# Softmax denominators summed on GpSimd instead of TensorE, and more buffers in the output stage, in an eight-core MoBA and short-convolution decoder layer

## The chip, the cores and the metric

The kernel runs on the 8 NeuronCores of one Trainium2 chip. Each core computes one of the 8 batch elements with the same program; no core talks to another. The metric is the device time in microseconds (us) of the slowest core. The page and every trace answer below are those of core 5, the slowest core of the profiled execution.

## What is computed

For one batch element of 4096 tokens and 1024 channels (8 heads of 128), the part that matters here is block-sparse causal attention. Keys lie in 16 blocks of 256. A query attends to its own block and to the 3 best fully-past blocks:

```python
lg_own = einsum(qc, k_own) + bias; lg_own = where(dist_own >= 0, lg_own, -inf)
lg_sel = einsum(qc, k_sel) + bias; lg_sel = where(selc < own, lg_sel, -inf)
p = softmax(concatenate([lg_sel, lg_own]), axis=-1)
attn = einsum(p_sel, v_sel) + einsum(p_own, v_own)
...
y_attn = (attn * silu(g_attn)) @ w_o_attn
y_conv = (short_conv(cb, cc, cx, conv_w) * silu(g_conv)) @ w_o_conv
merged = sigmoid(m_attn) * y_attn + sigmoid(m_conv) * y_conv
out = rmsnorm(x + gate * (merged @ w_out), final_g)
```

## The kernel before

Names: PE is TensorE, DVE is VectorE, ACT is ScalarE, POOL is GpSimd, SP is SyncE. Every engine runs its own list of instructions in the order in which the Python code appends them (`P.op`, `P.dma`); a helper adds a semaphore wait wherever an instruction reads or overwrites what another engine, or a transfer, has touched. On ACT, DVE and POOL an instruction also waits for an earlier one of its own engine when it reads or overwrites that one's result.

The stages, one after another, are: adaLN and the normalised input (hT), eight heads of attention, eight channel blocks of the gated convolution, the merge of both branches, and the output stage. Barriers stand between them, but not between heads.

**One head.** PE makes the transposed Q, K and gate (L398) and V (L423), then block scores; DVE picks the third-best score and turns what lies below it into a mask (L451, L454). The attention follows. It doesn't gather blocks: for each query block `qb` of 256 queries it visits all key blocks `jb` from 0 to `qb`, and adds a large negative number to the blocks not chosen. That is 136 steps a head (`steps`), 16 of them with `jb == qb`. In step i:

- `qk(i)`: PE multiplies K by Q into a bank of 512 columns, two matmuls of 256 columns (L468), and for past blocks adds the mask with two more (L473). For `jb >= qb - 1` DVE adds the position bias (L479) and ACT takes the exponential (L482); for the other blocks ACT does it straight from PSUM (L485). The result is `Pt[i % 4]`, 512 columns of bf16: two key halves by 256 queries. The score banks rotate by three, the `Pt` buffers by four.
- `pv(i)`, two steps later (`LAG = 2`): for each half PE multiplies V by Pt into bank `on` (L495), and a matrix of ones by Pt into bank `od` (L499), which gives the column sums, the softmax denominator, on all partitions.
- after the last step of a query block, DVE takes the reciprocal of the denominator (L505), multiplies (L507), and multiplies by the gate (L509). `on` and `od` are two banks each, by the parity of `qb`.

At a head's start POOL issues four weight loads for the next head (L262) and SP the bias table of this head; at its end SP stores the head's result (L519).

**Output stage.** For each of 32 tiles of 128 tokens: SP loads the x tile (L662), PE makes 16 matmuls of 512 columns (L667), DVE adds x (L671), ACT squares and sums (L674) and takes the root, DVE takes a reciprocal and scales (L681), SP stores the tile (L684). SP's order is load of tile tt, store of tile tt, load of tile tt+1, and so on. All buffers are two deep.

Of the kernel before, what the change touches and what calls it, by code (L numbers as in the profile page):

```python
# [7 lines left out]
F32 = mybir.dt.float32  # L8
# [166 lines left out]
def build_program(S, stop_after=None):  # L175
# [29 lines left out]
    with st:  # L205
# [165 lines left out]
        tq = [AR.alloc(256, F32) for _ in range(2)]  # L371
        P.op("pool", lambda e: e.memset(MnT, 0.0), writes=["MnT"])
# [8 lines left out]
        for h in range(H):  # L381
# [106 lines left out]

            def pv(i):
                qb, jb = steps[i]  # L490
                on, od = 3 + qb % 2, 5 + qb % 2
                for kt in range(2):
# [5 lines left out]
                        reads=[("V", jb // 2), ("Pt", i % 4)], writes=[bk(on)], signal=False)  # L498
                    P.op("pe", lambda e, kt=kt, i=i, od=od, first=first, last=last: e.matmul(  # L499
                        bank(od, 0, 256), lhsT=onesb[:], rhs=Pt[i % 4][:, kt * 256:(kt + 1) * 256],  # L500
                        start=first, stop=last),
                        reads=["onesb", ("Pt", i % 4)], writes=[bk(od)], signal=(kt == 1))
                if jb == qb:
                    r_, t_ = rec[qb % 2], tq[qb % 2]
                    P.op("dve", lambda e, od=od, r_=r_: e.reciprocal(out=r_, in_=bank(od, 0, 256)),  # L505
                         reads=[bk(od)], writes=[("rec", qb % 2)])
                    P.op("dve", lambda e, on=on, r_=r_, t_=t_: e.tensor_tensor(out=t_, in0=bank(on, 0, 256), in1=r_, op=ALU.mult),  # L507
                         reads=[bk(on), ("rec", qb % 2)], writes=[("tq", qb % 2)])
                    P.op("dve", lambda e, qb=qb, t_=t_, h=h: e.tensor_tensor(out=aGh[h % 2][:, qb * 256:(qb + 1) * 256], in0=t_,  # L509
                                                                        in1=GT[:, qb * 256:(qb + 1) * 256], op=ALU.mult),  # L510
                         reads=[("tq", qb % 2), ("GT", qb // 2)], writes=[("aGh", h % 2)])
# [148 lines left out]
        for tt in range(NT):  # L660
            k2 = tt % 2
            P.dma("sp", lambda e, tt=tt, k2=k2: e.dma_start(out=xt2[k2], in_=x[tt * 128:(tt + 1) * 128, :]), f"xt2{k2}",  # L662
                  writes=[("xt2", k2)])
            for half in range(2):
                bb = 4 + 2 * k2 + half
                for kc in range(8):
# [7 lines left out]
            P.op("act", lambda e, k2=k2, tt=tt: e.activation(out=junk2, in_=rb[k2], func=AF.Square, accum_out=ss2[:, tt:tt + 1]),  # L674
                 reads=[("rb", k2)], writes=[("ss2", tt), "junk2"])
# [80 lines left out]
```

How the kernel before makes its waits and increments, by code:

```python
            def body(eng):  # L135
                for rec in recs:
                    for semkey, val in rec["waits"]:
                        eng.wait_ge(sems[semkey], val)
                    if rec["fn"] is None:
                        continue
                    ins = rec["fn"](eng)
                    if rec["dma"] is not None:
                        ins.then_inc(sems[("dma", rec["dma"][0])], rec["dma"][1])
                    elif rec["signal"]:
                        ins.then_inc(sems[("eng", ename)], 1)
```

## Time and profile before

| what | value |
|---|---|
| time before, median of 2 runs | 3367.69 us (3295.82 to 3439.56) |
| device time of the profiled execution | 3089.91 us |
| its span on core 5, the slowest | 3088.2 us (all cores 3064.5 to 3088.2) |
| mean granted TensorE clock of core 5 | 0.937 |
| PE, DVE, ACT, POOL busy share | 86%, 37%, 36%, 4% |
| POOL instructions that are busy | 161 |

In the profile, busy time of PE counts matmuls that overlap, so the spacing of their starts says more than the time of one. L numbers are lines of the kernel before. An arrow in a row of groups points from inputs to outputs leftwards (out<-in); the time that an engine sat idle is put down to what ended the wait.

### The profile page before, as it was taken

The page shows a single profiled execution, that of the slowest core. Times are in us where ns is not written, and L with a number is a line of the kernel's source. Part 1 is how long each engine was busy: PE and PEld are TensorE (multiplying, and loading weights), DVE is VectorE, ACT ScalarE, POOL GpSimd, SP SyncE. Part 2 cuts the span into 40 slices and gives each one's busy share as a digit, 9 for nine tenths or more (in the row PEclk, how much of TensorE's full clock was granted, in tenths as well). Part 3 has the DMA queues.
Part 4 walks back from the last instruction along what each step waited for, and adds up shares of the span by engine and source line. Part 5 has one row for each costly group of instructions (what it writes and reads, how often), then busy time and mean ns, then how long its engine had stood idle before and what let it go on. Part 6 is the DMA issues. An engine that isn't in the chain of part 4 may idle for free.

```text
span 3088.2 us, 52314 instructions; the slowest of 8 cores (3064.5 to 3088.2 us)
## 1 busy us (share of the span) xinstructions
PE 2647.4 (86%) x19856; PEld 1899.4 (62%) x19856; DVE 1129.8 (37%) x1776; ACT 1112.4 (36%) x1918; POOL 126.4 (4%) x161
## 2 busy tenths in 40 slices
PE   7548998989989889899898989999959999975563
PEld 7525866858668576686775854444438888852221
DVE  0124415334153252432524435555523333332222
ACT  0233744637537366373663731111101111111111
POOL 1230000000000000000000000000020000000000
PEclk9969999999989999999999999999979999988766
DMA  5540010010100100001000012112072111113322
GB/s 157 151 119 11 2 28 8 19 18 2 28 8 1 35 1 26 11 2 35 1 22 1 1 28 55 28 31 52 14 140 52 42 29 42 42 62 109 120 99 101
DMA packets 66932, 133.94 MB, mean 43 GB/s; under 512 B 4864, under 2 KB 37632, under 8 KB 63360
## 3 DMA queue, kind: packets, MB, share of 16 engines
q1 hardware_dynamic: 52864, 105.43, 10.5%
q0 software_dynamic: 13824, 25.17, 5.3%
q8 instruction: 164, 2.69, 0.3%
q14 instruction: 80, 0.66, 0.1%
HBM read 122.20 MB, written 33.55 MB: 50 GB/s over the span
## 4 chain that ended last, share of the span: by engine, by line
PE 72%; DVE 9%; DMA 9%; ACT 5%; issue 3%; POOL 1%; SPq 1%; DVEq 0%; ACTq 0%; POOLq 0%
PE psum L544 14%; PE psum L615 14%; PE psum L398 11%; PE psum L495 7%; PE psum L499 6%; PE psum L468 6%; PE psum L473 6%; DMA arena<-x 6%; PE psum L423 4%; DVE psum L479 3%; PE psum L300 3%; ACT arena L482 2%; DMA arena<-wall 1%; DVE arena L681 1%; DVE arena L505 1%
## 5 line engine op out<-in xcount | busy, mean ns | idle before, releaser
L485 ACT ACTIVATE arena<-psum,small 128x512 bf16<-128x512 f32 x840 | 575.1, 687 | 131.7 <-PE psum L473 120.5
L495 PE MATMUL psum<-arena 128*128 128x256 bf16 x2176 | 542.1, 276 | 89.5 <-ACT arena L482 86.2
L499 PE MATMUL psum<-arena,onesb 128*128 128x256 bf16 x2176 | 542.6, 276 | 0.0
L468 PE MATMUL psum<-arena 128*128 128x256 bf16 x2176 | 529.7, 277 | 0.0
L473 PE MATMUL psum<-arena,Emat 128*128 128x256 bf16 x1920 | 478.6, 276 | 2.8 <-DVE arena L454 2.8
L544 PE MATMUL psum<-hT,wring 128*128 128x512 bf16 x2048 | 444.5, 380 | 7.6 <-DMA aGd<-arena 7.6
L544 PEld LDWEIGHTS psum<-hT,wring 128*128 128x128 bf16 x2048 | 200.9, 98 | 251.0 <-issue 10.9
L398 PE MATMUL psum<-hT,wring 128*128 128x512 bf16 x1536 | 334.3, 380 | 6.9 <-issue 6.9
L495 PEld LDWEIGHTS psum<-arena 128*128 128x128 bf16 x2176 | 214.8, 99 | 151.3 <-issue 125.5
L505 DVE RECIPROCAL arena<-psum 128x256 f32<-128x256 f32 x128 | 224.9, 1757 | 218.5 <-PE psum L499 216.4
L667 PE MATMUL psum<-arena,hT 128*128 128x512 bf16 x512 | 176.9, 523 | 130.1 <-DVE arena L671 116.3
L479 DVE TENSOR_TENSOR psum<-psum,arena 128x512 f32<-128x512 f32 x248 | 166.2, 697 | 332.1 <-PE psum L473 331.6
L615 PE MATMUL psum<-arena 128*128 128x256 bf16 x2048 | 247.9, 274 | 31.3 <-DMA arena<-wall 21.4
L398 PEld LDWEIGHTS psum<-hT,wring 128*128 128x128 bf16 x1536 | 150.6, 98 | 187.7 <-issue 9.0
L615 PE MATMUL psum<-hT,arena 128*128 128x256 bf16 x2048 | 247.8, 274 | 5.4 <-DMA arena<-wall 5.1
L615 PEld LDWEIGHTS psum<-arena 128*128 128x128 bf16 x2048 | 200.5, 98 | 59.1 <-issue 35.1
L468 PEld LDWEIGHTS psum<-arena 128*128 128x128 bf16 x2176 | 215.5, 99 | 29.5 <-issue 1.7
L499 PEld LDWEIGHTS psum<-arena,onesb 128*128 128x128 bf16 x2176 | 214.7, 99 | 25.5
L615 PEld LDWEIGHTS psum<-hT,arena 128*128 128x128 bf16 x2048 | 200.6, 98 | 32.3 <-issue 8.3
L482 ACT ACTIVATE arena<-psum 128x512 bf16<-128x512 f32 x248 | 146.3, 597 | 190.7 <-DVE psum L479 179.8
L620 ACT ACTIVATE arena<-psum 128x512 f32<-128x512 f32 x128 | 76.4, 597 | 382.9 <-PE psum L615 382.9
L667 PEld LDWEIGHTS psum<-arena,hT 128*128 128x128 bf16 x512 | 62.9, 127 | 243.9 <-issue 226.3
(82 smaller groups left out, 1933.5 us busy)
## 6 DMA issues: line engine op xcount, KB each, us to landing
arena<-x SPq DMA_DIRECT2D x64, 512.0 KB, 4.9
wring<-wall POOLq DMA_DIRECT2D x64, 256.0 KB, 4.5
out<-arena SPq DMA_DIRECT2D x32, 512.0 KB, 2.9
arena<-wada SPq DMA_DIRECT2D x6, 2048.0 KB, 8.9
aGd<-arena SPq DMA_DIRECT2D x8, 1024.0 KB, 4.7
cGd<-arena SPq DMA_DIRECT2D x8, 1024.0 KB, 4.4
arena<-aGd SPq DMA_DIRECT2D x16, 512.0 KB, 4.1
arena<-cGd SPq DMA_DIRECT2D x16, 512.0 KB, 5.3
```

The lines of the kernel that those rows point to most:

```text
L398: P.op("pe", lambda e, b=b, kc=kc, tc=tc, w_=w_: e.matmul(bank(b), lhsT=w_[:, kc * 128:(kc + 1) * 128], rhs=hT3[:, kc, tc * 512:(tc + 1) * ...
L468: P.op("pe", lambda e, kt=kt, qb=qb, jb=jb, sbk=sbk: e.matmul(bank(sbk, kt * 256, (kt + 1) * 256), lhsT=KT[:, jb * 256 + kt * 128:jb * 256 ...
L473: P.op("pe", lambda e, kt=kt, qb=qb, jb=jb, sbk=sbk: e.matmul(bank(sbk, kt * 256, (kt + 1) * 256), lhsT=Emat3[:, jb, :], rhs=MnT[:, qb * 2 ...
L479: P.op("dve", lambda e, sbk=sbk, off=off, bts=bts: e.tensor_tensor(out=bank(sbk), in0=bank(sbk), in1=bts[:, off:off + 512], op=ALU.add), r ...
L482: P.op("act", lambda e, sbk=sbk, i=i: e.activation(out=Pt[i % 4], in_=bank(sbk), func=AF.Exp), reads=[bk(sbk)], writes=[("Pt", i % 4)])
L485: P.op("act", lambda e, sbk=sbk, i=i, h=h: e.activation(out=Pt[i % 4], in_=bank(sbk), func=AF.Exp, bias=c31s[:, h:h + 1]), reads=[bk(sbk), ...
L495: P.op("pe", lambda e, kt=kt, jb=jb, i=i, on=on, first=first, last=last: e.matmul(bank(on, 0, 256), lhsT=V3[:, jb * 2 + kt, :], rhs=Pt[i % ...
L499: P.op("pe", lambda e, kt=kt, i=i, od=od, first=first, last=last: e.matmul(bank(od, 0, 256), lhsT=onesb[:], rhs=Pt[i % 4][:, kt * 256:(kt ...
L505: P.op("dve", lambda e, od=od, r_=r_: e.reciprocal(out=r_, in_=bank(od, 0, 256)), reads=[bk(od)], writes=[("rec", qb % 2)])
L544: P.op("pe", lambda e, wi=wi, w_=w_, kc=kc, tc=tc: e.matmul(bank(wi + 4 * (tc % 2)), lhsT=w_[:, kc * 128:(kc + 1) * 128], rhs=hT3[:, kc, t ...
L615: P.op("pe", lambda e, bb=bb, off=off, w_=w_, kc=kc, rhs=rhs: e.matmul(bank(bb, off, off + 256), lhsT=w_[:, kc * 128:(kc + 1) * 128], rhs=rhs,
L667: P.op("pe", lambda e, bb=bb, kc=kc, tt=tt, half=half: e.matmul(bank(bb), lhsT=hT3[:, kc, tt * 128:(tt + 1) * 128], rhs=Wg3[:, kc, half * ...
```

## The change

It has two parts.

**Denominators.** The matmuls with the ones matrix leave `pv`. In their place POOL keeps a running sum in f32, `accP` (512 columns, two of them by the parity of `qb`): the first step of a query block copies Pt, each other step adds Pt. After the last step POOL folds the two halves (`accF`, 256 columns), rounds the sum to bf16 (`dhi`) and takes what the rounding lost (`dlo`). A new function `finalize(qb)` sums both over the partitions with two matmuls with the ones matrix, and then has the same three DVE instructions as before. It stands on PE's list one step later than the query block's last `pv`, behind the next step's `qk` and `pv`. `Pt[i % 4]` now has two readers, PE and POOL.

**Output stage.** `xt2` and `ot` become four deep, `rb` three, and the PSUM banks rotate over all four pairs instead of two. The order of the instructions on each engine, and on SP, is as it was.

```diff
@@ -369,6 +369,10 @@
         aGh = [AR.alloc(S, BF16) for _ in range(2)]
         rec = [AR.alloc(256, F32) for _ in range(2)]
         tq = [AR.alloc(256, F32) for _ in range(2)]
+        accP = [AR.alloc(512, F32) for _ in range(2)]
+        accF = [AR.alloc(256, F32) for _ in range(2)]
+        dhi = [AR.alloc(256, BF16) for _ in range(2)]
+        dlo = [AR.alloc(256, BF16) for _ in range(2)]
...
@@ -486,6 +490,22 @@
                                                                      bias=c31s[:, h:h + 1]),
                          reads=[bk(sbk), "c31s"], writes=[("Pt", i % 4)])
 
+                a2 = qb % 2
+                if jb == 0:
+                    P.op("pool", lambda e, i=i, a2=a2: e.tensor_copy(out=accP[a2], in_=Pt[i % 4]),
+                         reads=[("Pt", i % 4)], writes=[("acc", a2)])
+                else:
+                    P.op("pool", lambda e, i=i, a2=a2: e.tensor_tensor(out=accP[a2], in0=accP[a2], in1=Pt[i % 4], op=ALU.add),
+                         reads=[("Pt", i % 4), ("acc", a2)], writes=[("acc", a2)])
+                if jb == qb:
+                    P.op("pool", lambda e, a2=a2: e.tensor_tensor(out=accF[a2], in0=accP[a2][:, 0:256], in1=accP[a2][:, 256:512],
+                                                                  op=ALU.add),
+                         reads=[("acc", a2)], writes=[("accF", a2)])
+                    P.op("pool", lambda e, a2=a2: e.tensor_copy(out=dhi[a2], in_=accF[a2]),
+                         reads=[("accF", a2)], writes=[("dhi", a2)])
+                    P.op("pool", lambda e, a2=a2: e.tensor_tensor(out=dlo[a2], in0=accF[a2], in1=dhi[a2], op=ALU.subtract),
+                         reads=[("accF", a2), ("dhi", a2)], writes=[("dlo", a2)])
+
             def pv(i):
                 qb, jb = steps[i]
                 on, od = 3 + qb % 2, 5 + qb % 2
@@ -495,27 +515,37 @@
                     P.op("pe", lambda e, kt=kt, jb=jb, i=i, on=on, first=first, last=last: e.matmul(
                         bank(on, 0, 256), lhsT=V3[:, jb * 2 + kt, :], rhs=Pt[i % 4][:, kt * 256:(kt + 1) * 256],
                         start=first, stop=last),
-                        reads=[("V", jb // 2), ("Pt", i % 4)], writes=[bk(on)], signal=False)
-                    P.op("pe", lambda e, kt=kt, i=i, od=od, first=first, last=last: e.matmul(
-                        bank(od, 0, 256), lhsT=onesb[:], rhs=Pt[i % 4][:, kt * 256:(kt + 1) * 256],
-                        start=first, stop=last),
-                        reads=["onesb", ("Pt", i % 4)], writes=[bk(od)], signal=(kt == 1))
-                if jb == qb:
-                    r_, t_ = rec[qb % 2], tq[qb % 2]
-                    P.op("dve", lambda e, od=od, r_=r_: e.reciprocal(out=r_, in_=bank(od, 0, 256)),
-                         reads=[bk(od)], writes=[("rec", qb % 2)])
-                    P.op("dve", lambda e, on=on, r_=r_, t_=t_: e.tensor_tensor(out=t_, in0=bank(on, 0, 256), in1=r_, op=ALU.mult),
-                         reads=[bk(on), ("rec", qb % 2)], writes=[("tq", qb % 2)])
-                    P.op("dve", lambda e, qb=qb, t_=t_, h=h: e.tensor_tensor(out=aGh[h % 2][:, qb * 256:(qb + 1) * 256], in0=t_,
+                        reads=[("V", jb // 2), ("Pt", i % 4)], writes=[bk(on)], signal=(kt == 1))
+
+            def finalize(qb):
+                on, od = 3 + qb % 2, 5 + qb % 2
+                a2 = qb % 2
+                P.op("pe", lambda e, od=od, a2=a2: e.matmul(bank(od, 0, 256), lhsT=onesb[:], rhs=dhi[a2], start=True, stop=False),
+                     reads=["onesb", ("dhi", a2)], writes=[bk(od)], signal=False)
+                P.op("pe", lambda e, od=od, a2=a2: e.matmul(bank(od, 0, 256), lhsT=onesb[:], rhs=dlo[a2], start=False, stop=True),
+                     reads=["onesb", ("dlo", a2)], writes=[bk(od)], signal=True)
...
             n = len(steps)
+            pend = []
             for i in range(n + LAG):
                 if i < n:
                     qk(i)
                 if i - LAG >= 0:
                     pv(i - LAG)
+                    while pend and pend[0][1] <= i:
+                        finalize(pend.pop(0)[0])
+                    if steps[i - LAG][1] == steps[i - LAG][0]:
+                        pend.append((steps[i - LAG][0], i + 1))
+            for qb_, _ in pend:
+                finalize(qb_)
...
-        xt2 = [AR.alloc(1024, F32) for _ in range(2)]
-        rb = [AR.alloc(1024, F32) for _ in range(2)]
-        ot = [AR.alloc(1024, F32) for _ in range(2)]
+        xt2 = [AR.alloc(1024, F32) for _ in range(4)]
+        rb = [AR.alloc(1024, F32) for _ in range(3)]
+        ot = [AR.alloc(1024, F32) for _ in range(4)]
...
         for tt in range(NT):
-            k2 = tt % 2
-            P.dma("sp", lambda e, tt=tt, k2=k2: e.dma_start(out=xt2[k2], in_=x[tt * 128:(tt + 1) * 128, :]), f"xt2{k2}",
-                  writes=[("xt2", k2)])
+            k4 = tt % 4
+            k3 = tt % 3
+            P.dma("sp", lambda e, tt=tt, k4=k4: e.dma_start(out=xt2[k4], in_=x[tt * 128:(tt + 1) * 128, :]), f"xt2{k4}",
+                  writes=[("xt2", k4)])
             for half in range(2):
-                bb = 4 + 2 * k2 + half
+                bb = 2 * k4 + half
                 for kc in range(8):
                     P.op("pe", lambda e, bb=bb, kc=kc, tt=tt, half=half: e.matmul(
                         bank(bb), lhsT=hT3[:, kc, tt * 128:(tt + 1) * 128], rhs=Wg3[:, kc, half * 512:(half + 1) * 512],
                         start=(kc == 0), stop=(kc == 7)),
-                        reads=["Wg"], writes=[bk(bb)], signal=(kc == 7 and half == 1))
-            P.op("dve", lambda e, k2=k2: e.tensor_tensor(out=rb[k2], in0=psum[:, (4 + 2 * k2) * 512:(4 + 2 * k2) * 512 + 1024],
-                                                         in1=xt2[k2], op=ALU.add),
-                 reads=[bk(4 + 2 * k2), bk(5 + 2 * k2), ("xt2", k2)], writes=[("rb", k2)])
...
-            P.op("dve", lambda e, k2=k2, tt=tt: e.scalar_tensor_tensor(out=ot[k2], in0=rb[k2], scalar=rstd2[:, tt:tt + 1], in1=fgb[:],
...
-                 reads=[("rb", k2), ("rstd2", tt), "fgb"], writes=[("ot", k2)])
-            P.dma("sp", lambda e, tt=tt, k2=k2: e.dma_start(out=out[tt * 128:(tt + 1) * 128, :], in_=ot[k2]), f"out{k2}",
-                  reads=[("ot", k2)], writes=[("out", tt)])
+                 reads=[("rb", k3), ("rstd2", tt), "fgb"], writes=[("ot", k4)])
+            P.dma("sp", lambda e, tt=tt, k4=k4: e.dma_start(out=out[tt * 128:(tt + 1) * 128, :], in_=ot[k4]), f"out{k4}",
+                  reads=[("ot", k4)], writes=[("out", tt)])
```

## Rows read from the trace of the kernel before

**Rows 1.** The page: busy time, share of the span and instructions of each engine.

```profile
PE 2647.4 (86%) x19856; PEld 1899.4 (62%) x19856; DVE 1129.8 (37%) x1776; ACT 1112.4 (36%) x1918; POOL 126.4 (4%) x161
```

**Rows 2.** The page: costliest groups in the attention (busy us, mean ns, idle before).

```profile
L485 ACT ACTIVATE arena<-psum,small 128x512 bf16<-128x512 f32 x840 | 575.1, 687 | 131.7 <-PE psum L473 120.5
L495 PE MATMUL psum<-arena 128*128 128x256 bf16 x2176 | 542.1, 276 | 89.5 <-ACT arena L482 86.2
L499 PE MATMUL psum<-arena,onesb 128*128 128x256 bf16 x2176 | 542.6, 276 | 0.0
```

**Rows 3.** Timeline of SP's issues: start us, duration us, line; stores of two heads' results.

```profile
1604.68 0.33 SPq L519 DMA_DIRECT2D aGd<-arena  x1
...
1802.58 0.33 SPq L519 DMA_DIRECT2D aGd<-arena  x1
```

**Rows 4.** Timeline of PE in head 6: first matmuls, a plain step, the next projection.

```profile
1468.97 0.82 PE L468 MATMUL psum<-arena 128*128 128x256 bf16 x3
...
1583.23 0.27 PE L473 MATMUL psum<-arena,Emat 128*128 128x256 bf16 x1
...
1584.10 0.27 PE L473 MATMUL psum<-arena,Emat 128*128 128x256 bf16 x1
...
1601.52 4.70 PE L398 MATMUL psum<-hT,wring 128*128 128x512 bf16 x21
```

**Rows 5.** Timeline of ACT in head 6: two exponentials back to back, one that waits.

```profile
1586.75 1.41 ACT L485 ACTIVATE arena<-psum,small 128x512 bf16<-128x512 f32 x2
1588.35 0.69 ACT L485 ACTIVATE arena<-psum,small 128x512 bf16<-128x512 f32 x1 [0.19 <-PE psum L473]
```

**Rows 6.** Groups of POOL's instructions by form: busy us, mean ns, idle before.

```profile
L339 POOL TENSOR_SCALAR arena<-arena,stat 128x1024 bf16<-128x1024 f32 x32 | 35.2, 1117 | 157.9 <-DVE stat L335 157.9
L262 POOL DMA_DIRECT2D wring<-wall x64 | 34.0, 535 | 1550.8 <-PE psum L398 1036.7 <-PE psum L544 319.9 <-PE psum L423 193.1
L627 POOL COPY hT<-arena 128x2048 bf16<-128x2048 bf16 x16 | 30.3, 1893 | 440.5 <-DVE arena L624 440.5
...
L284 POOL TENSOR_SCALAR_AFFINE_SELECT pmask<-pmask 128x512 f32<-128x512 f32 x1 | 0.9, 876 | 0.1
```

**Rows 7.** Timeline of POOL: an instruction, and the next, which waits for its result.

```profile
8.66 0.53 POOL L282 MEMSET pmask<- 128x512 f32 x1
9.32 0.88 POOL L284 TENSOR_SCALAR_AFFINE_SELECT pmask<-pmask 128x512 f32<-128x512 f32 x1
```

**Rows 8.** Timeline of ACT at the start of head 6's attention.

```profile
1470.78 1.28 ACT L482 ACT_TABLE_LOAD   x1 [25.14 <-DVE psum L479]
1472.08 1.08 ACT L482 ACTIVATE arena<-psum 128x512 bf16<-128x512 f32 x2
```

**Rows 9.** Timeline of PE in head 6, two matmuls after a wait of 2 us.

```profile
1481.95 0.42 PE L499 MATMUL psum<-arena,onesb 128*128 128x256 bf16 x1
1482.16 0.42 PE L468 MATMUL psum<-arena 128*128 128x256 bf16 x1
```

**Rows 10.** Groups of DVE's instructions for one query block, by form.

```profile
L505 DVE RECIPROCAL arena<-psum 128x256 f32<-128x256 f32 x128 | 224.9, 1757 | 218.5 <-PE psum L499 216.4
...
L509 DVE TENSOR_TENSOR arena<-arena 128x256 bf16<-128x256 f32 x128 | 54.5, 426 | 18.5 <-DVE arena L507 11.7 <-ACT arena L485 0.2
```

**Rows 11.** Timeline of SP's issues in the output stage: a store, load, store.

```profile
2855.79 0.34 SPq L684 DMA_DIRECT2D out<-arena  x1
2856.22 0.38 SPq L662 DMA_DIRECT2D arena<-x  x1
2865.10 0.34 SPq L684 DMA_DIRECT2D out<-arena  x1
```

**Rows 12.** Timeline of DVE in the output stage, the same tile as in rows 11.

```profile
2860.45 1.23 DVE L671 TENSOR_TENSOR arena<-psum,arena 128x1024 f32<-128x1024 f32 x1 [4.73 <-DMA arena<-x]
...
2863.74 1.28 DVE L681 SCALAR_TENSOR_TENSOR arena<-arena,stat,fgb 128x1024 f32<-128x1024 f32 x1 [0.17 <-DVE stat L679]
```

**Rows 13.** Busy time in a stretch of the output stage (us, engines, PEclk, DMA share, GB/s).

```profile
2800.00:3060.00 260.00, 152.62 (x429) 53.58 (x428) 72.17 (x81) 39.01 (x81) 0.00 (x0) 0.73 0.33 110
```

More of the change, by code:

```diff
@@ new lines, in finalize @@
+            def finalize(qb):
[5 more added lines that the diff above has]
+                     reads=["onesb", ("dlo", a2)], writes=[bk(od)], signal=True)
+                r_, t_ = rec[qb % 2], tq[qb % 2]
+                P.op("dve", lambda e, od=od, r_=r_: e.reciprocal(out=r_, in_=bank(od, 0, 256)),
+                     reads=[bk(od)], writes=[("rec", qb % 2)])
+                P.op("dve", lambda e, on=on, r_=r_, t_=t_: e.tensor_tensor(out=t_, in0=bank(on, 0, 256), in1=r_, op=ALU.mult),
+                     reads=[bk(on), ("rec", qb % 2)], writes=[("tq", qb % 2)])
+                P.op("dve", lambda e, qb=qb, t_=t_, h=h: e.tensor_tensor(out=aGh[h % 2][:, qb * 256:(qb + 1) * 256], in0=t_,
@@ L510, in pv @@
                                                                         in1=GT[:, qb * 256:(qb + 1) * 256], op=ALU.mult),
-                         reads=[("tq", qb % 2), ("GT", qb // 2)], writes=[("aGh", h % 2)])
+                     reads=[("tq", qb % 2), ("GT", qb // 2)], writes=[("aGh", h % 2)])
             n = len(steps)
+            pend = []
             for i in range(n + LAG):
@@ L669, in build_program @@
                         start=(kc == 0), stop=(kc == 7)),
-                        reads=["Wg"], writes=[bk(bb)], signal=(kc == 7 and half == 1))
-            P.op("dve", lambda e, k2=k2: e.tensor_tensor(out=rb[k2], in0=psum[:, (4 + 2 * k2) * 512:(4 + 2 * k2) * 512 + 1024],
-                                                         in1=xt2[k2], op=ALU.add),
-                 reads=[bk(4 + 2 * k2), bk(5 + 2 * k2), ("xt2", k2)], writes=[("rb", k2)])
-            P.op("act", lambda e, k2=k2, tt=tt: e.activation(out=junk2, in_=rb[k2], func=AF.Square, accum_out=ss2[:, tt:tt + 1]),
-                 reads=[("rb", k2)], writes=[("ss2", tt), "junk2"])
+                        reads=["Wg", "gbc"], writes=[bk(bb)], signal=(kc == 7 and half == 1))
+            P.op("dve", lambda e, k4=k4, k3=k3: e.tensor_tensor(out=rb[k3], in0=psum[:, (2 * k4) * 512:(2 * k4) * 512 + 1024],
+                                                         in1=xt2[k4], op=ALU.add),
+                 reads=[bk(2 * k4), bk(2 * k4 + 1), ("xt2", k4)], writes=[("rb", k3)])
+            P.op("act", lambda e, k3=k3, tt=tt: e.activation(out=junk2, in_=rb[k3], func=AF.Square, accum_out=ss2[:, tt:tt + 1]),
+                 reads=[("rb", k3)], writes=[("ss2", tt), "junk2"])
             P.op("act", lambda e, tt=tt: e.activation(out=sq2[:, tt:tt + 1], in_=ss2[:, tt:tt + 1], func=AF.Sqrt, bias=epsc,
@@ L680, in build_program @@
                  reads=[("sq2", tt)], writes=[("rstd2", tt)])
[L681 removed]
+            P.op("dve", lambda e, k3=k3, k4=k4, tt=tt: e.scalar_tensor_tensor(out=ot[k4], in0=rb[k3], scalar=rstd2[:, tt:tt + 1], in1=fgb[:],
                                                                        op0=ALU.mult, op1=ALU.mult),
[L683 to L685 removed]
+                 reads=[("rb", k3), ("rstd2", tt), "fgb"], writes=[("ot", k4)])
+            P.dma("sp", lambda e, tt=tt, k4=k4: e.dma_start(out=out[tt * 128:(tt + 1) * 128, :], in_=ot[k4]), f"out{k4}",
+                  reads=[("ot", k4)], writes=[("out", tt)])
             out_keys.append(("out", tt))
```

## The prediction

> **What bounds the kernel now.** I read the page first, for who is busy: TensorE 86% of the span, GpSimd (POOL) 4% with 161 instructions [rows 1]. Then the costliest groups, to see which stage carries the time: the exponentials and the matmuls of the attention lead, and the ones-matrix matmuls (L499) alone are 2176 instructions [rows 2]. They never wait (0.0 idle), so what they cost is their place on TensorE's list. Then the timelines, for the pace of one head. The result stores of two consecutive heads lie 1802.58 - 1604.68 = 197.9 us apart [rows 3]. Of that the attention of head 6 takes, from its first matmul to the first of the next projection, 1601.52 - 1468.97 = 132.6 us [rows 4]. It is the only part of a head that the change touches. A plain step (8 matmuls) repeats after 1584.10 - 1583.23 = 0.87 us, 0.109 us a matmul [rows 4]. ScalarE needs 0.71 us for one of two exponentials back to back, and in a plain step sits idle 0.19 us for TensorE's mask matmul [rows 5]. So TensorE paces the plain steps, with ScalarE 0.16 us behind it, and POOL does nothing.
>
> **Removed from TensorE.** Two of 8 matmuls in a plain step, two of 6 in the 16 steps with `jb == qb`; two come back per query block. 6 x 0.109 = 0.65 us would be left, less than ScalarE's 0.71. With POOL free of charge a step would take 0.71, and 120 x 0.16 x 8 heads = 154 us would go, somewhat more or less at the ends of query blocks. That is what the change can win at most here.
>
> **Added to POOL.** Per head 136 steps with one instruction each (16 copies of Pt to f32, 120 additions of 512 columns), and 16 times a fold, a copy to bf16 and a subtraction, each of 256 columns. All work on one running sum, so each waits for the one before. The trace has no two-input operation on POOL, so I bound it from POOL's own rows [rows 6]:
>
> - below: an addition costs what one input costs, L339 at 1117 ns for 1024 columns, so 0.56 us for 512;
> - between: the select over 512 f32 columns, 0.88 us;
> - above: the two inputs are taken one after the other, 2 x 0.56 = 1.12 us.
>
> I take 1.12. The select reads one input and is already over the one-input rate, so this engine pays for what it does per element, and an addition needs twice the reads. To each comes the gap to a dependent next instruction: 9.32 - (8.66 + 0.53) = 0.13 us [rows 7]. One-input rates are 0.92 (L627, bf16) to 1.09 ns a column (L339), so a copy of 512 is 0.52, of 256 is 0.28.
>
> By head: 120 x (1.12 + 0.13) = 150.0; 16 x (0.52 + 0.13) = 10.4; fold, copy, subtraction (0.56 + 0.13) + (0.28 + 0.13) + (0.56 + 0.13) = 1.79, x 16 = 28.6. POOL is occupied 189 us a head, where the whole attention takes 132.6 today.
>
> **Does anything cover it?** No. The exponential of step i+4 writes the Pt that POOL's addition of step i reads, so ScalarE, and TensorE behind it, can be at most four steps ahead of POOL. `finalize` stands on TensorE's in-order list: the next `qk` and `pv` are queued behind its wait for `dlo`. Only three exponentials can then be ready, which keep POOL fed (3 x 1.25 us) while TensorE resumes; POOL doesn't starve, it is the pace. And the last `finalize` of a head stands ahead of the next head's projections, so no POOL work slides under those 65 us.
>
> POOL starts after the first exponential: the table load starts 1.8 us after the first matmul, and with two exponentials in 1.08 the first ends at about 1472.68, 3.7 us in [rows 4, 8]. Two ones matmuls at the end are 0.3 us. Attention of a head: 3.7 + 189.0 + 0.3 = 193.0 us, 60.4 more than 132.6. Eight heads: +483 us.
>
> The Trainium skill (GPSIMD Engine Reference, section Performance versus the Vector engine) gives a two-input f32 addition of 2048 elements as 4497 ns. An estimate from it is 1.12 us for 512; by it the sum would be the same 483 us. The trace before has no row for it.
>
> **What moves at no cost.** The reciprocal and its two products (1.76 + 0.43 + 0.43 us [rows 10]) come a step later; a query block of POOL time covers them, 2.4 us for a block of one step and more beyond (the first blocks may lose a microsecond or two). POOL's four weight loads for the next head, 0.54 us each [rows 6], now queue behind the previous head's additions, but come at the head's start, ahead of a projection of 65 us in which POOL is idle; the data is wanted a whole head later. SP's stores and loads keep their order.
>
> **Output stage.** The buffers don't help. The load of tile tt+1 stands on SP's list behind the store of tile tt, and that is unchanged: the load is issued 0.43 us after the store (2855.79, 2856.22), then the next store comes at 2865.10, 9.31 us after the last [rows 11]. In between the chain is: load to DVE's addition 2860.45, DVE idle 4.73 us for it; root and square; scaling from 2863.74 to 2865.02 [rows 12]. It closes on itself through SP, whatever the number of buffers. TensorE, at 16 matmuls in 5.3 to 6 us a tile, is covered by this chain and will only run further ahead. Cost and gain 0; if the loads did run ahead, TensorE's pace would allow some 32 x (9.3 - 5.5) = 120 us of gain.
>
> **TensorE's clock.** In the attention TensorE will be busy 0.65 of each 1.25 us. In the output stage, where it is busy 152.6 of 260 us, the granted clock is 0.73, between 1.2 and 2.4 GHz [rows 13]; after a wait of 2 us in head 6 matmuls lie 0.21 us apart instead of 0.109 [rows 9]. At the low level a plain step is 6 x 0.213 = 1.28 us, 0.03 above POOL's. If it were low throughout, at most 120 x 0.03 x 8 = 29 us; a head's total of 120 x 1.28 + 16 x 0.85 + 16 x 0.43 = 174 us stays under POOL's 189. I take 0.
>
> **The sum.** 3089.9 + 483 = 3573 us against the profiled execution. The runs' median (3367.7) is 278 us above that execution, and no view says where. If the next runs lie as the profile, 3573. If they exceed it as these do (a factor 1.090), but not in the attention, where POOL now sets the pace, it is 0.090 x (3089.9 - 8 x 132.6) = 183 more: 3756. I take the middle, 3660.
>
> **Rivals.**
>
> - *A, the forecast* (chance 0.66): POOL at the two-input price paces the attention.
> - *B, POOL at the middle price* of 0.88 us: additions 120 x 1.01 = 120.7, copies 10.4, the three at the end 1.55 x 16 = 24.7, and 4.0 around: 159.8 a head, +27.2 x 8 = +218: 3308 against the profile, about 3400 by the same middle. For it: the select's row is the only other f32 operation over 512 columns. Against it: it has one input. 0.12.
> - *C, the other side: POOL keeps up*, an addition at 0.56 us. 120 x 0.69 + 10.4 + 16 x 1.23 + 4.0 = 116.9 a head, -15.7 x 8 = -126 us: 2964 against the profile, some 3050 with the same 92. It decides at the price a of an addition for which 136 a + 26.3 = 132.6 - 14.4, a = 0.68 us. For it: copies run near 1 ns a column. Against: nothing shows two operands at the speed of one. 0.06; a further 0.04 for a price near 0.68 that leaves the time within 2%.
> - *D, VectorE and POOL get in each other's way*. Once per query block VectorE's product with the gate (L509) has both inputs in SBUF, 0.43 us [rows 10], while POOL reads SBUF all the time. If POOL stands still for it, 16 x 0.43 x 8 = 55 us on top: 3715. In the trace POOL never works beside L509, so nothing shows it. 0.12. The Trainium skill (SBUF — State Buffer, section Who interferes with whom) says that a VectorE instruction with two SBUF inputs contends with a GpSimd instruction that reads SBUF, and that the second to start is blocked; this speaks against the change, by this size.
> - *E, the output stage does get faster* by its 120 us: only together with A, so 3540 and still slower; the order on SP's list excludes it but for a chance that counts within A.
>
> **Range and chances.** Low end 3400: B at its middle. High end 3850: A with the full 183, D's 55 and the clock's 29 (3840). What lies outside is C and what is near the break-even, and additions dearer than 1.12. This kernel's measurement can tell about 2% from no change. Faster by over 2%: C, 0.06. Within 2%: 0.04. Slower: A, B and D, 0.90. For A alone the range is 3550 to 3780.
>
> **What would show it.** In the profile after: POOL busy some 1400 us with 1.1 us an addition and about 1.25 from start to start; a head's pitch near 258 us; PE and ACT in the attention waiting for POOL, the exponentials (L482, L485) above all; a granted clock under the 0.937 of now; the output stage still 9.3 us a tile, DVE waiting for x. Wrong at once would be: additions under 0.68 us; exponentials waiting for PE as before; or loads of x that are issued ahead of stores.

## The result and the profile after

The changed kernel takes 3735.6 us, median of 11 runs, against a median of 3202.9 us over 10 runs of the kernel before. In some executions the cores of one die have a lower granted TensorE clock and take some per cent longer: they are in these two medians but in no ratio, and without them the kernel before takes 3083 to 3110 us. The ratio is 1.205 (95% interval 1.200 to 1.210): the change makes the kernel slower by a fifth.

The profiled execution of the changed kernel has a span of 3915.8 us at a mean granted clock of 0.80 (before: 3088.2 us at 0.937). I take from it only what the clock doesn't touch. For the lengths of the stages I use the profile of `denom_only` below, which has the same attention, a span of 3728.4 us and a clock of 0.86. L numbers are lines of the kernel that each profile belongs to.

The page of the changed kernel: busy time by engine, POOL's slices (the busy share of each fortieth of the span, in tenths), and its costliest group.

```profile
PE 2937.9 (75%) x17936; PEld 1860.6 (48%) x17936; DVE 1132.3 (29%) x1776; ACT 1114.3 (28%) x1918; POOL 1536.2 (39%) x1633
...
POOL 0318828728738648558368368200001000000000
...
L498 POOL TENSOR_TENSOR arena<-arena 128x512 f32<-128x512 f32 x960 | 1109.8, 1156 | 173.5 <-ACT arena L486 38.0
```

POOL has gone from 126 to 1536 us [rows 1]. Its slices read 8 inside each attention; in the lower ones between lie the projections. The timeline of POOL in `denom_only`, one query block of ten steps: a copy, nine additions, then fold, copy to bf16 and subtraction.

```profile
2312.12 0.61 POOL L495 CAST arena<-arena 128x512 f32<-128x512 bf16 x1
2312.87 11.60 POOL L498 TENSOR_TENSOR arena<-arena 128x512 f32<-128x512 f32 x9
2324.62 0.72 POOL L501 TENSOR_TENSOR arena<-arena 128x256 f32<-128x256 f32 x1
2325.53 0.40 POOL L504 CAST arena<-arena 128x256 bf16<-128x256 f32 x1 [0.19 <-POOL arena L501]
2326.07 0.67 POOL L506 TENSOR_TENSOR arena<-arena 128x256 bf16<-128x256 f32 x1
2326.68 0.61 POOL L495 CAST arena<-arena 128x512 f32<-128x512 bf16 x1
```

In this block POOL waits for no other engine; between instructions that depend on each other lie gaps of 0.13 to 0.2 us. An addition takes 1.16 us (the mean of all), and nine of them take 2324.62 - 2312.87 = 11.75 us, 1.31 from start to start. A step was 0.87 us on TensorE [rows 4]. Where TensorE stands still shows in the waits of the same kernel (us in total, times, longest):

```profile
PE psum L523 <- POOL arena L504: 378.8, 121, 5.5
```

L523 is the first matmul of `finalize`. All but 7 of the 128 query blocks end with TensorE waiting for POOL, 3.1 us on average. The length of one attention, in TensorE's timeline of `denom_only`: the last head's projections begin, its attention begins, its last `finalize`.

```profile
2164.57 1.87 PE L402 MATMUL psum<-hT,wring 128*128 128x512 bf16 x4
...
2231.51 0.73 PE L472 MATMUL psum<-arena 128*128 128x256 bf16 x3
...
2441.25 0.37 PE L525 MATMUL psum<-arena,onesb 128*128 128x256 bf16 x1 [0.44 <-POOL arena L506]
```

The attention ends near 2441.4, shortly after this last matmul has started: 2441.4 - 2231.5 = 209.9 us, against 132.6 [rows 4]. (The other seven heads of `denom_only` give 209.7 to 210.3.) It is 77.3 us more, 618 us for eight heads. The projection part is 2231.51 - 2164.57 = 66.9 us against 197.9 - 132.6 = 65.3. These two are 631 of the 640 us between the spans 3728.4 and 3088.2.

The output stage is where it was. SP's timeline in the changed kernel, to be read against [rows 11]:

```profile
3708.54 0.34 SPq L715 DMA_DIRECT2D out<-arena  x1
3708.97 0.38 SPq L693 DMA_DIRECT2D arena<-x  x1
3717.79 0.34 SPq L715 DMA_DIRECT2D out<-arena  x1
```

9.25 us from store to store, the load still 0.43 us behind the store.

### The profile page after: what moved, and what is told of

Read it like the earlier page. It is cut to its first block, busy times and chain, and to the rows that moved or that the text cites. A ratio compares the mean times of both kernels' runs of the same rounds, so it can differ in the third digit from the quotient of the medians.

```text
span 3915.8 us, 53842 instructions; the slowest of 8 cores (3770.0 to 3915.8 us)
## 1 busy us (share of the span) xinstructions
PE 2937.9 (75%) x17936; PEld 1860.6 (48%) x17936; DVE 1132.3 (29%) x1776; ACT 1114.3 (28%) x1918; POOL 1536.2 (39%) x1633
## 4 chain that ended last, share of the span: by engine, by line
PE 45%; POOL 31%; DMA 7%; issue 7%; DVE 6%; ACT 3%; POOLq 1%; SPq 0%; DVEq 0%; ACTq 0%
POOL arena L498 24%; PE psum L574 13%; PE psum L645 13%; PE psum L402 10%; DMA arena<-x 4%; PE psum L427 3%; POOL arena L501 2%; PE psum L300 2%; POOL arena L504 1%; POOL arena L506 1%; POOL arena L495 1%; DMA arena<-wall 1%; DVE arena L712 1%; DVE arena L702 1%; DVE arena L528 1%
## 5 line engine op out<-in xcount | busy, mean ns | idle before, releaser
L498 POOL TENSOR_TENSOR arena<-arena 128x512 f32<-128x512 f32 x960 | 1109.8, 1156 | 173.5 <-ACT arena L486 38.0
L489 ACT ACTIVATE arena<-psum,small 128x512 bf16<-128x512 f32 x840 | 570.8, 688 | 637.2 <-PE psum L477 472.6
L472 PE MATMUL psum<-arena 128*128 128x256 bf16 x2176 | 649.8, 325 | 0.0
L515 PE MATMUL psum<-arena 128*128 128x256 bf16 x2176 | 500.1, 318 | 191.9 <-ACT arena L486 125.1
L477 PE MATMUL psum<-arena,Emat 128*128 128x256 bf16 x1920 | 589.8, 325 | 2.9 <-DVE arena L458 2.9
L574 PE MATMUL psum<-hT,wring 128*128 128x512 bf16 x2048 | 529.8, 432 | 9.3 <-DMA aGd<-arena 9.3
L402 PE MATMUL psum<-hT,wring 128*128 128x512 bf16 x1536 | 380.1, 416 | 6.9 <-issue 6.9
L515 PEld LDWEIGHTS psum<-arena 128*128 128x128 bf16 x2176 | 221.7, 113 | 336.0 <-issue 281.6
L523 PE MATMUL psum<-arena,onesb 128*128 128x256 bf16 x128 | 44.0, 344 | 373.6 <-POOL arena L504 373.6
L495 POOL CAST arena<-arena 128x512 f32<-128x512 bf16 x128 | 78.0, 609 | 595.7 <-ACT arena L486 595.7
L645 PE MATMUL psum<-arena 128*128 128x256 bf16 x2048 | 286.1, 301 | 28.6 <-DMA arena<-wall 20.2
L645 PE MATMUL psum<-hT,arena 128*128 128x256 bf16 x2048 | 285.4, 301 | 4.3 <-DMA arena<-wall 4.1
L472 PEld LDWEIGHTS psum<-arena 128*128 128x128 bf16 x2176 | 248.6, 115 | 63.3 <-issue 1.8
L483 DVE TENSOR_TENSOR psum<-psum,arena 128x512 f32<-128x512 f32 x248 | 164.2, 693 | 324.5 <-PE psum L477 317.2
L477 PEld LDWEIGHTS psum<-arena,Emat 128*128 128x128 bf16 x1920 | 224.5, 117 | 64.5 <-issue 6.1
L645 PEld LDWEIGHTS psum<-arena 128*128 128x128 bf16 x2048 | 218.7, 107 | 75.0 <-issue 32.5
L657 POOL COPY hT<-arena 128x2048 bf16<-128x2048 bf16 x16 | 30.3, 1893 | 511.3 <-DVE arena L654 511.3
```

The costliest lines, as they stand in the source:

```text
L402: P.op("pe", lambda e, b=b, kc=kc, tc=tc, w_=w_: e.matmul(bank(b), lhsT=w_[:, kc * 128:(kc + 1) * 128], rhs=hT3[:, kc, tc * 512:(tc + 1) * ...
L472: P.op("pe", lambda e, kt=kt, qb=qb, jb=jb, sbk=sbk: e.matmul(bank(sbk, kt * 256, (kt + 1) * 256), lhsT=KT[:, jb * 256 + kt * 128:jb * 256 ...
L477: P.op("pe", lambda e, kt=kt, qb=qb, jb=jb, sbk=sbk: e.matmul(bank(sbk, kt * 256, (kt + 1) * 256), lhsT=Emat3[:, jb, :], rhs=MnT[:, qb * 2 ...
L483: P.op("dve", lambda e, sbk=sbk, off=off, bts=bts: e.tensor_tensor(out=bank(sbk), in0=bank(sbk), in1=bts[:, off:off + 512], op=ALU.add), r ...
L489: P.op("act", lambda e, sbk=sbk, i=i, h=h: e.activation(out=Pt[i % 4], in_=bank(sbk), func=AF.Exp, bias=c31s[:, h:h + 1]), reads=[bk(sbk), ...
L498: P.op("pool", lambda e, i=i, a2=a2: e.tensor_tensor(out=accP[a2], in0=accP[a2], in1=Pt[i % 4], op=ALU.add), reads=[("Pt", i % 4), ("acc", ...
```

## The experiments

My theory: the occupancy of POOL's in-order list is the pace of the attention, and the output stage's buffers do nothing because SP's order closes the chain. The rivals: TensorE's lower clock, the latency of the loop through four Pt buffers, contention with VectorE, and an output stage that gains something.

### denom_only: the denominators without the new output stage

The edit is against the changed kernel; `rb`, `ot` and the PSUM banks go back to two as well.

```diff
-        xt2 = [AR.alloc(1024, F32) for _ in range(4)]
+        xt2 = [AR.alloc(1024, F32) for _ in range(2)]
...
```

> The changed attention with the output stage of the kernel before. If the output stage's buffers are worth nothing (its chain closes through SP), the time is that of the changed kernel, about 1.205 times before (3715 to 3740 us), and the profile has a tile pitch of 9.3 us in the output stage and about 210 us for the attention of a head. If the buffers bring something that the attention's loss hides, this kernel is slower than the changed one by that much, some 30 to 120 us. If TensorE's clock in the attention sets part of the pace, the attention of a head lies above POOL's own occupancy (207 us) by more than 5 us.

Measured: ratio 1.2067 (1.2045 to 1.2089), 3720.6 us. The whole loss is in the attention. Busy time in the last head's attention (us; PE, PEld, DVE, ACT, POOL, then the granted clock), first here, then in the changed kernel's own profile:

```profile
2234.00:2441.00 207.00, 129.22 (x807) 87.58 (x807) 57.99 (x74) 89.21 (x137) 176.17 (x184) 0.78 0.00 1
```

```profile
2264.56:2474.60 210.04, 135.40 (x817) 91.65 (x816) 60.04 (x78) 90.16 (x137) 176.29 (x184) 0.74 0.00 1
```

The attention is 209.9 us at a mean clock of 0.78 and 210.0 us at 0.74: the lower TensorE clock didn't lengthen it. POOL is busy 176 us in both.

### output_only: the output stage's buffers alone

The edit is against the kernel before; `rb`, `ot` and the banks follow as in the change.

```diff
-        xt2 = [AR.alloc(1024, F32) for _ in range(2)]
+        xt2 = [AR.alloc(1024, F32) for _ in range(4)]
...
```

> The kernel before with the deeper buffers of the output stage alone. Chain through SP: same time, ratio 0.998 to 1.002, pitch 9.3 us a tile. Rival, buffers let TensorE or the loads run ahead with effect: ratio 0.96 to 0.99.

Measured: ratio 1.0009 (0.9991 to 1.0027). Nothing gained, nothing lost. The tile pitch is 9.36 us here (stores at 2855.24 and 2864.60).

### output_prefetch: the same, and the order on SP's list changed

```diff
...
+        for t_ in range(3):
+            load_x(t_)
         for tt in range(NT):
-            P.dma("sp", ... x[tt * 128:(tt + 1) * 128, :] ..., writes=[("xt2", k4)])
+            if tt + 3 < NT:
+                load_x(tt + 3)
```

> As output_only, and the load of x for tile tt+3 is put on SP's list ahead of the store of tile tt. If the order on SP's list was what held the stage, the tile falls from 9.3 us to the next bound: TensorE's 16 matmuls, 3.5 us at the high clock, 5.5 in the mixed state of now, or the chain DVE, ACT, DVE of one tile, some 5.5 us, because DVE's list takes the tiles one after the other. So 32 x (9.3 - 5.5) = about 120 us less, ratio 0.955 to 0.97. If the order was not the cause, ratio 1.00.

Measured: ratio 0.9512 (0.9489 to 0.9535), 2936.4 us, 150 less than before. SP's timeline, then VectorE's, then TensorE's, and the busy time in a stretch of the stage:

```profile
2847.48 0.34 SPq L692 DMA_DIRECT2D out<-arena  x1
2847.91 0.39 SPq L662 DMA_DIRECT2D arena<-x  x1
2851.97 0.34 SPq L692 DMA_DIRECT2D out<-arena  x1
```

```profile
2842.84 1.22 DVE L679 TENSOR_TENSOR arena<-psum,arena 128x1024 f32<-128x1024 f32 x1
2845.78 0.16 DVE L687 RECIPROCAL stat<-stat 128x1 f32<-128x1 f32 x1 [1.73 <-ACT stat L684]
2846.12 1.28 DVE L689 SCALAR_TENSOR_TENSOR arena<-arena,stat,fgb 128x1024 f32<-128x1024 f32 x1 [0.17 <-DVE stat L687]
2847.32 1.22 DVE L679 TENSOR_TENSOR arena<-psum,arena 128x1024 f32<-128x1024 f32 x1
```

```profile
2848.69 3.61 PE L675 MATMUL psum<-arena,hT 128*128 128x512 bf16 x16 [0.87 <-DVE arena L679]
```

```profile
2780.00:2900.00 120.00, 102.83 (x458) 44.16 (x466) 67.37 (x80) 40.25 (x82) 0.00 (x0) 1.00 0.69 225
```

A tile is 4.49 us, and 32 x (9.31 - 4.49) = 154 us. DVE no longer waits for x, as it did for 4.73 us a tile [rows 12]. The next bound is its own order: it adds, waits 1.73 us for ACT's square and root, scales, and only then adds the next tile. TensorE's 16 matmuls take 3.61 us there, at a granted clock of 1.00 (2780 to 2900 us) instead of 0.73 [rows 13]. So 5.5 us a tile was too high on both counts: the slow matmuls were a result of the stall, and the chain of DVE, ACT and DVE, 5.5 us by this expectation, is 4.49.

### eight_pt: the changed kernel with eight Pt buffers

```diff
-        Pt = [AR.alloc(512, BF16) for _ in range(4)]
+        Pt = [AR.alloc(512, BF16) for _ in range(8)]
```

> The changed kernel with eight Pt buffers in place of four. ACT's exponentials wait for POOL to free Pt in the changed kernel. If POOL's occupancy is the pace, four or eight buffers make no difference: attention of a head 208 to 211 us, time within 0.3% of the changed kernel. If the loop exponential, addition, buffer free was the pace (a latency), the attention falls to the 0.71 us of ACT a step, towards 140 us a head.

Measured: 3719.9 us in the profiled run, span 3718.3; the head pitch (from one head's store to the next) is 2433.27 - 2156.62 = 276.7 us against 276.9 in `denom_only`. The waits move, TensorE's at `finalize` from 378.8 to 484.0 us, and the time stays. So it is not the latency of the buffer loop.

### half_columns: half of each addition

The denominator misses half of its terms, so that the price of the addition changes and nothing else.

```diff
-  e.tensor_tensor(out=accP[a2], in0=accP[a2], in1=Pt[i % 4], op=ALU.add)
+  e.tensor_tensor(out=accP[a2][:, 0:256], in0=accP[a2][:, 0:256], in1=Pt[i % 4][:, 0:256], op=ALU.add)
```

> The changed kernel with POOL's running addition over 256 of the 512 columns only; the other half of each later step is left out of the denominator. Everything else stands. The changed kernel's L506 and L501 (256 columns) took 0.67 and 0.72 us, so an addition should take about 0.65 plus the gap of 0.13. If POOL's occupancy is the pace, a head's attention falls from 210 to 120 x 0.78 + 16 x (0.74 + 2.2) + 4 = about 145 us and the time to about 3200 us. If TensorE's low clock was the pace, its 6 x 0.21 us a step stay, the attention stays above 174 us, and the time above 3430.

Measured, in a single run: 3336.6 us, a head's pitch 2053.72 - 1822.92 = 230.8 us, the projection part 66.8, so an attention of 164.0, 46 less. The pace follows the price of the addition, and the attention lies under the 174 us that a TensorE at the low level would need: that rival falls. But it is 19 us over the forecast of 145. The group in POOL's list:

```profile
L498 POOL TENSOR_TENSOR arena<-arena 128x256 f32<-128x256 f32 x960 | 645.4, 672 | 265.0 <-ACT arena L486 92.2 <-ACT arena L489 63.4 <-POOL arena L498 0.7
```

An addition is 0.67 us, and POOL now waits 92.2 + 63.4 us for exponentials, 19 us a head, which is the whole excess. At that price POOL is no longer the only pace. Most of this waiting lies before the last two additions of a query block: the handovers at the ends of the blocks are not covered any more.

### two_sums: additions that don't depend on the one before

```diff
-        accP = [AR.alloc(512, F32) for _ in range(2)]
+        accP = [AR.alloc(512, F32) for _ in range(4)]
...
+                a4 = 2 * a2 + jb % 2
...
```

Even and odd key blocks have sums of their own: the first two steps of a query block are copies, the later ones add, and one addition more (L503) joins the two sums at its end.

> The changed kernel with two running sums per query block, for even and odd key blocks, added at its end: an addition doesn't depend on the one just before it. It splits the price of a step, 1.28 us from start to start, into the work and the wait for the own result. If the gap of 0.13 us is that wait, additions lie 1.15 us or less apart: 105 x 1.15 + 15 x 1.28 + 31 x 0.74 + 16 x 2.2 + 4 = 202 us a head, 8 x 8 = 64 us less than the changed kernel. If it isn't, 216 us a head, 50 us more.

Measured, in a single run: 3751.3 us, no gain; the attention of a head is 210 to 213 us. The timeline of POOL, from a block of 14 steps (two copies and the first of its twelve additions stand ahead), and the group of L503 (busy us, mean ns of one):

```profile
1840.13 12.44 POOL L499 TENSOR_TENSOR arena<-arena 128x512 f32<-128x512 f32 x11 [0.24 <-ACT arena L489]
1852.72 1.26 POOL L503 TENSOR_TENSOR arena<-arena 128x512 f32<-128x512 f32 x1
```

```profile
L503 POOL TENSOR_TENSOR arena<-arena 128x512 f32<-128x512 f32 x120 | 151.3, 1261 | 17.2
```

Eleven independent additions take 12.44 us: (12.44 - 1.15) / 10 = 1.13 from start to start instead of 1.31. So 0.18 us of a step is the wait for the own result. But L503 costs 1.40 us with its gap in each block, so that additions, copies and L503 together, without waits, take 158 us a head instead of 168. And POOL now waits 74.6 + 21.2 us for exponentials, 12 us a head where it was 4.7. These waits give the gain back; the expectation of 202 us had L503 in it and left them out.

### sum_on_dve: the sums on VectorE

```diff
-                    P.op("pool", lambda e, ...: e.tensor_tensor(out=accP[a2], in0=accP[a2], in1=Pt[i % 4], op=ALU.add),
+                    P.op("dve", lambda e, ...: e.tensor_tensor(out=accP[a2], in0=accP[a2], in1=Pt[i % 4], op=ALU.add),
```

> The changed kernel with all the new sums on VectorE instead of POOL. VectorE's rows have 0.69 us for 512 columns of two inputs, 0.43 for 256, and it is already busy 60 us a head there. If an in-order engine's occupancy is the pace, whichever it is: 60 + 120 x (0.69 + 0.1) + 16 x (0.5 + 0.1 + 1.5) = about 190 us a head, 3560 us in all: less than with POOL, still more than before. If the loss were special to POOL, the attention would come near 115 to 132 us a head.

Measured, in a single run: 3742.9 us. An addition is 0.69 us there, as expected, and still nothing is won. Busy time in 210 us of the last head (PE, PEld, DVE, ACT, POOL, clock), and the largest wait on VectorE in that kernel:

```profile
2245.00:2455.00 210.00, 136.10 (x810) 87.76 (x808) 161.98 (x259) 88.38 (x137) 0.00 (x0) 0.74 0.00 1
```

```profile
ACT arena L486 <- DVE psum L483: 588.5, 197, 6.1
```

VectorE is busy 162 of 210 us, not all of it. The position bias of a step (L483) must be added before its exponential, and it now stands behind sums that wait for earlier exponentials (VectorE waits 218.8 us for them before its additions); ScalarE waits 588 us for it, against 179.8 in the kernel before. Two engines with in-order lists that feed each other wait in turn. My sum of occupancies (190 us) left that out. So a loss of this size doesn't need POOL, and here a cheaper addition on a busier engine bought nothing.

### ones_last_only: what the removal is worth

```diff
+                    if jb == qb:
                         P.op("pe", lambda e, ...: e.matmul(bank(od, 0, 256), lhsT=onesb[:], rhs=Pt[i % 4]..., 
```

> The kernel before with the matmuls of the ones matrix left out but for the last step of each query block, so the denominator misses the other steps, and nothing on POOL in their place. It gives what the removal would be worth if the sums cost nothing: by the prediction 0.16 us in each of 120 steps a head, 154 us, ratio 0.950. pairs_prefetch, which took half of them away and won nothing, speaks for less: if the steps at the ends of query blocks and a lower TensorE clock in the first blocks eat it, 20 to 100 us, ratio 0.97 to 0.99. The late query blocks should then have steps of 0.71 to 0.73 us, and the first ones be no shorter than before.

Measured: ratio 0.9533 (0.9514 to 0.9551), 2941 us, 143 less than before. Over the eight stores the head pitch is (1660.56 - 398.15) / 7 = 180.3 us, and (1802.58 - 414.25) / 7 = 198.3 before: 18.0 less, 144 us in all. The prediction's 154 was nearly right, and the doubt in this expectation was not.

### pairs_prefetch and late_pairs_prefetch: POOL does only what it can hide

Both have `output_prefetch` in them, and eight Pt buffers. POOL adds the two Pt of a pair of key blocks into bf16, and the ones matmuls run once a pair, two steps after the pair's last `pv`. The second does so only in query blocks 8 to 15; in blocks 0 to 7 it has the ones matmuls in each step, but also two steps later than before. The line of the second (`pairs_prefetch` has it without `and qb >= 8`):

```diff
+                if jb % 2 == 1 and qb >= 8:
...
+                    P.op("pool", lambda e, ...: e.tensor_tensor(out=Ps[ip % 4], in0=Pt[(i - 1) % 8], in1=Pt[i % 8], op=ALU.add),
```

> The kernel before with two edits: loads of x three tiles ahead of the stores, as in output_prefetch, and POOL adding only the two Pt of a pair of key blocks, into bf16, eight Pt buffers, the matmuls with ones on the pair's sum two steps after the pair's last pv. POOL has 64 additions of about 1.2 us a head, 77 us, under the 132 of the attention, so it isn't the pace; TensorE loses 128 matmuls of 0.109 us a head, 14 us, down to 0.765 us a step, still above ScalarE's 0.71. So 14 x 8 = 112 us less than output_prefetch: about 2830 us, ratio 0.917. If the removed matmuls are covered by other waits at the ends of query blocks, half of it or nothing: 2880 to 2936. If POOL's pair sum comes too late for its matmul, more than 2936.

> As pairs_prefetch, with the pair sums only in query blocks 8 to 15; blocks 0 to 7 take the matmuls with ones in each step, as in the kernel before. In pairs_prefetch a block of 12 to 15 came 1.1 to 1.75 us sooner than before and blocks 4 to 7 came later by 7.6 us together, at a lower granted clock. If these two were the whole balance, the late blocks' 8 us a head are won and nothing is lost: 8 x 8 = 65 us less than output_prefetch, about 2870 us, ratio 0.930. If the gain of the late blocks depends on what the early ones do, no change against output_prefetch: 2936, ratio 0.951.

Measured: the profiled run of `pairs_prefetch` took 2939.6 us, within 0.2% of `output_prefetch`. Its attention was no shorter than before: the pitch is 1803.90 - 1605.64 = 198.3 us. Busy time in three stretches of one attention, first of the kernel before, then of `pairs_prefetch`:

```profile
1470.00:1500.00 30.00, 20.27 (x161) 16.06 (x162) 19.79 (x27) 14.76 (x24) 0.00 (x0) 0.93 0.00 1
1500.00:1530.00 30.00, 29.32 (x264) 25.22 (x263) 15.85 (x20) 21.91 (x34) 0.00 (x0) 1.00 0.01 1
1530.00:1560.00 30.00, 29.66 (x272) 26.15 (x270) 11.38 (x15) 22.15 (x34) 0.00 (x0) 1.00 0.01 2
```

```profile
1470.00:1500.00 30.00, 20.53 (x126) 14.21 (x126) 19.36 (x23) 12.81 (x20) 9.21 (x8) 0.78 0.00 1
1500.00:1530.00 30.00, 23.16 (x192) 19.15 (x190) 15.02 (x20) 18.02 (x29) 13.91 (x13) 0.94 0.01 1
1530.00:1560.00 30.00, 28.82 (x261) 25.02 (x259) 15.98 (x18) 23.98 (x39) 21.29 (x19) 1.00 0.01 2
```

The first 60 us hold 318 matmuls instead of 425 (some are left out by design), and ScalarE does 49 instructions instead of 58: the short blocks fall behind, at a granted clock of 0.78 and 0.94 instead of 0.93 and 1.00. In the third stretch ScalarE does 39 instead of 34. VectorE's reciprocals, one at the end of each query block, show this other half; the last two of head 6 before, then in `pairs_prefetch`:

```profile
1587.87 1.76 DVE L505 RECIPROCAL arena<-psum 128x256 f32<-128x256 f32 x1 [1.81 <-PE psum L499]
...
1601.79 1.76 DVE L505 RECIPROCAL arena<-psum 128x256 f32<-128x256 f32 x1 [1.65 <-PE psum L499]
```

```profile
1590.59 1.76 DVE L529 RECIPROCAL arena<-psum 128x256 f32<-128x256 f32 x1 [3.34 <-PE psum L523]
...
1602.76 1.76 DVE L529 RECIPROCAL arena<-psum 128x256 f32<-128x256 f32 x1 [2.79 <-PE psum L523]
```

The last block ends 1602.76 - 1590.59 = 12.2 us after the one before in `pairs_prefetch`, and 1601.79 - 1587.87 = 13.9 us in the kernel before. `late_pairs_prefetch` keeps only the good half: ratio 0.9353 (0.9330 to 0.9375), 2883.6 us, head pitch 1746.85 - 1556.00 = 190.9 us. Its gain over `output_prefetch` is 53 us (2936.4 - 2883.6), of the 65 expected. It beats both kernels of this case.

What the short blocks lose in `pairs_prefetch` is in part open. It isn't the later place of the ones matmuls alone: `late_pairs_prefetch` has them as late, and its block 7 comes 1472.45 - 1432.89 = 39.6 us after block 0 in head 6, where it was 1513.62 - 1473.52 = 40.1 before and is 1522.69 - 1476.85 = 45.8 in `pairs_prefetch`. Nor is it VectorE's product beside POOL's additions: blocks 4 to 6 of that head take 24.8 us instead of 18.1, and the product before each of the three took its usual 0.43 us. The wait for the pair's sum and the lower clock of TensorE remain, and weren't told apart.

## Why the prediction was right or wrong

**The direction and the pace: right.** POOL's list is the pace of the attention (`half_columns` follows its price; eight buffers and a lower clock change nothing), the last `finalize` holds the next head's projections, POOL is busy 1410 us more (some 1400 foretold), and the granted clock is under 0.937. The 154 us that the removed matmuls are worth was measured as 144 (`ones_last_only`).

**The size: too small, in two steps.** The first step that failed is the conversion to the runs ("I take the middle, 3660"). The sum said 3573 against a profiled execution of 3089.9, a ratio of 1.156. I moved it halfway towards two runs whose median was 3367.7, and so stated 3660 against 3367.7: the forecast loss shrank from 483 to 292 us, a ratio of 1.087. Measured: 1.205, which rests on 3083 to 3110 us for the kernel before. So the trace's own 3089.9 was the base to keep. That the stated 3660 is near the 3735.6 measured is luck: 87 us were added for a wrong reason, and they make up for part of the next error.

**The second step that failed is the size of the terms in the sum**, 193.0 us a head, where 209.9 was measured: 16.9 us a head, 135 us in all. By its terms:

| term | forecast, us a head | measured |
|---|---|---|
| 120 additions | 150.0 (1.12 + 0.13) | 156.7 (1.306 from start to start) |
| 16 copies | 10.4 (0.52 + 0.13) | 12.0 (2312.87 - 2312.12 = 0.75) |
| fold, copy, subtraction | 28.6 (1.79) | 33.0 (2326.68 - 2324.62 = 2.06) |
| POOL waiting for exponentials | 0 | 4.7 (37.9 us in all) |
| start and end | 4.0 | the rest, 3.5 |

The price of the addition, taken at twice the one-input row, 1.12 us, was 1.16: the bound from above was the nearest, and still 0.04 too low. The gap to a dependent instruction was taken from a single pair of rows [rows 7] as 0.13; in a chain of additions it is 0.15 from end to start, and `two_sums` shows 1.13 from start to start without the dependence. And the price of the short instructions doesn't halve with their columns: 256 columns take 0.67 and 0.72 us where I had 0.56, the copy 0.40 where I had 0.28. A price by the column, from rows of 1024 and 2048 columns, leaves out a part that 256 columns pay in full: from (1156 - 672) / 256 = 1.9 ns a column and 0.67 us for 256 columns (`half_columns`) an estimate of it is 0.19 us. The waiting of POOL at the short query blocks stood in the sum with nothing ("the first blocks may lose a microsecond or two").

**The rivals.** B (0.88 us) and C (POOL keeps up) fell with the measured 1.16. C's break-even was wrong too: at 256 columns, a price of 0.67 us and below the 0.68 I had named, the attention was 164 us, not 132.6. Some 13 us of that are the copies and the three instructions at a block's end, which I had too cheap, and 19 us are the waits for exponentials, which come out once POOL's list is no longer full. D, VectorE and POOL in each other's way, is there but on the other side. The product with the gate (L532, min, median and max in ns), then POOL's addition, in `denom_only`:

```profile
L532 DVE TENSOR_TENSOR arena<-arena x128: 424/426/1358, 298.8 to 2444.1; 128x256 bf16<-128x256 f32 x128
```

```profile
L498 POOL TENSOR_TENSOR arena<-arena x960: 1150/1152/1237, 296.4 to 2437.7; 128x512 f32<-128x512 f32 x192
```

It is VectorE's product that stretches, from 0.43 to up to 1.36 us; POOL's addition never exceeds its median by more than 0.09 us. It happens seldom here: 2 of the 128 products took over 1 us, and all together lost 3.5 us, since most of them start in the last 0.15 us of an addition. In `pairs_prefetch` it is the rule, with a median of 1.12 us for the same product (L533); two of them:

```profile
1517.19 1.11 DVE L533 TENSOR_TENSOR arena<-arena 128x256 bf16<-128x256 f32 x1 [0.17 <-DVE arena L531]
...
1525.08 1.13 DVE L533 TENSOR_TENSOR arena<-arena 128x256 bf16<-128x256 f32 x1
```

By the rule of the Trainium skill (SBUF — State Buffer, section Who interferes with whom) the second to start is blocked, and that fits this: a product of 1.29 us in `denom_only` began 0.15 us after the start of an addition and ended 0.28 us after its end. No instruction waits for that product's result in `denom_only`, so it costs nothing there, and my 55 us were charged to the wrong engine. E, the output stage: cost and gain 0, confirmed twice; the room behind it was 150 us, not 120.

**What was looked for.** I had the exponentials waiting for POOL "above all". They do for only 127 us (L489 74.8, L486 52.0 in `denom_only`); the wait shows chiefly as TensorE at `finalize`, 378.8 us, with ScalarE waiting for TensorE behind it (L489 for L477 488.6 us, where the same wait was 120.5 before [rows 2]). The pitch of 258 us looked for was 276.9.

## What to carry to other kernels

Before moving work to an idle engine, multiply its price per step, with the gap to a dependent instruction, by the steps, and compare with the pace of the stage: 1.31 us against 0.87 settled this case, whatever was saved elsewhere. That the work fits under the pace is needed, but not enough: 64 pair sums a head, 74 us of POOL under an attention of 132, won nothing, and 48 of them, in the long query blocks alone, won 53 us. Deeper buffers help only if the list that issues the loads lets them run ahead; moving the load ahead of the store gave the 5% that the buffers alone didn't. And price short instructions from rows of their own length: the part that doesn't depend on length weighs most there.

## What the runs showed of the hardware

- A two-input addition on POOL takes 1.15 to 1.16 us for 512 columns, with both inputs and the output in bf16 (`pairs_prefetch`) as with one f32 and one bf16 input (`denom_only`). With both inputs in f32 it takes 1.26 us (L503 of `two_sums`, 1259 to 1268 ns in 120 instances).
- Additions in a dependent chain on POOL start 1.31 us apart, independent ones 1.13, just less than the 1.15 that each shows as its duration.
- A VectorE product with two inputs in SBUF, beside POOL's additions, took up to 1.36 us instead of 0.43 in `denom_only` (2 of 128 over 1 us) and a median of 1.12 in `pairs_prefetch`; POOL's additions in `denom_only` took no more than 0.09 longer.
- TensorE's granted clock follows the stall: 0.78 in the attention where TensorE waits for POOL, 1.00 in the output stage once its loads run ahead, where it was 0.73 before.
